# The gated feed-forward stage in three parts with block products, its weight remainders on VectorE; two dense products begin with four chunks

## The chip, the cores and the metric

The kernel runs on one core of a Trainium2 chip. The metric is the device time of one execution in microseconds (us), the median of several runs. The engines are TensorE (PE: matmuls; PEld: its weight loads), VectorE (DVE), ScalarE (ACT), GpSimd (POOL) and SyncE (SP), which only issues the loads and stores. Each engine works through its own list of instructions in order, and the engines wait for each other by semaphores.

## What is computed

Two transformer blocks on 512 tokens of width 1024, all in fp32. Shortened to the places the change touches:

```
x = x + nsa_mixer(rmsnorm(x))                        # first block
x = x + memory_cross_attention(rmsnorm(x), mem)
gate, val = split(rmsnorm(x) @ w_up)                 # w_up 1024 x 5632: 2816 gate and 2816 value channels
x = x + (silu(causal_dwconv(gate, 3 taps)) * val) @ w_down   # w_down 2816 x 1024: "FFN"
x = rmsnorm(x)                                       # end of the first block
h = rmsnorm(x)                                       # second block
qk = silu(causal_dwconv(h @ w_qk, 4 taps))           # 1024 channels: "ml_qk"
i, f = h @ w_if; v = h @ w_v; o = h @ w_o; ...       # gates (8 rows), "ml_v", "ml_o", two mixers, merge
x = x + merged @ w_out
x = x + square(relu(rmsnorm(x) @ w_up2)) @ w_down2   # width 4096: "MLP"
x = x + sigmoid(rmsnorm(x) @ w_gate) * (p @ w_proj)  # "ple_g"
return rmsnorm(x)
```

## The kernel before

Activations lie transposed in SBUF: `xt` holds x as 8 chunks of 128 channels by 512 tokens. Every large product is done as three products of rounded halves: `mm3` (its matmuls have line L801) multiplies the weights' high part with the input's high part, the high part with the input's remainder, and the weights' remainder with the input's high part. A dense output tile of 128 channels is therefore 8 chunks x 3 = 24 matmuls of 512 columns into one bank of PSUM.

Weights come in panels of 2048 columns (1 MB) into two slots of `ring`, loaded by SyncE as a slot becomes free. ScalarE rounds each half panel (128x1024) into `w_hi` (L1598), and GpSimd forms the remainder `w_lo` (L3221, helpers `low` and `low_slot`) for all phases but one. Phases and their panels are numbered in a table (`PAIR0`, `TILE0`, `PANEL0`).

**FFN.** It runs in two halves: 12 tiles up (`ffn_up_a`), their part of the down product (`ffn_down_a`), 10 tiles up (`ffn_up_b`), and theirs (`ffn_down_b`). For a tile TensorE makes 24 matmuls for the gate and 24 for the value. VectorE (`ffn_hidden`) scales the gate by the norm's factor, does the three taps, scales the value (L2679), multiplies both (L2682) and splits the product into two rounded parts (L2314, L2316). ScalarE applies silu. The down product (`product_down`) is dense: 8 outputs, 12 or 10 chunks each, three matmuls of 512 columns per chunk.

**Last quarter of the FFN and start of ml_qk.** As the last down product's tiles end, VectorE adds each to x (L2337), ScalarE rounds the next input's chunk (`h_hi`, L1666) and squares it (L1669), VectorE makes the remainder `h_lo` (L2339) and adds the squares to two sums of squares, `acc2` (weighted, L2345) and `acc` (L2347), chunk by chunk. ml_qk (`product_gained`) starts with seven chunks of its first tile, then sums the squares over the channels with `ones` matmuls (`token_sums`), does seven chunks of the second tile, spreads the norm factor over the partitions with `ident` matmuls (`spread_rows`), and then the rest. In between VectorE and ScalarE turn the sums into the factor `r_tok` (L2694 to L2702). After it VectorE takes the eight tiles: it scales each (L2710, `q_st`), does four taps (L2380, three times L2382), and ScalarE applies silu. Behind all eight, in VectorE's order, stands the write of the eight gate rows (L2726, `spare`). TensorE meanwhile goes on to ml_v, and in the midst of it stands `ml_forget`, a matmul on these rows, so that all behind it on TensorE waits for them.

**MLP.** It has the form that the FFN takes in the change. Four parts of eight tiles; after each, the part's share of the down product by two sets of seven block products: outputs and inner channels are halved, and tokens are halved to 256, and seven products of sums and differences of the blocks do the work of eight. A product is 2 output tiles x 4 chunks x 3 matmuls of 256 columns. VectorE makes the weight remainders there (L3040; GpSimd only those of the first four units), the sums of weight blocks (L3030), the combinations of the hidden chunks and their remainders (L2988 to L3011), and the additions to x (L3027).

**ple_g.** At the MLP's end the same chain of h_hi, h_lo (L3071) and squares (L3076, through one buffer `sqt`) feeds `ple_g`, which does seven chunks each of two tiles, the last chunks, the sums, and the rest.

## Time and profile before

| | before |
|---|---|
| median of three runs | 1807.95 us (1806.75 to 1808.19) |
| the profiled execution, and its span | 1808.13 us, 1806.4 us |
| granted TensorE clock | 0.998 of full |
| PE, DVE, ACT, POOL busy | 98%, 62%, 45%, 41% of the span |
| FFN, first tiles to the last down product | about 511 to 873 us of the span |
| ml_qk to the forget gate's matmul | 873 to 934 us |
| MLP's end, and the start of ple_g | 1746 us |

The span is the time between the first and the last instruction of the profiled execution; the rest of its time lies around it. Shares are averages over the whole span. A stretch where TensorE is busy from end to end can only be shortened by less work on TensorE; a wait there costs its full length.

### The profile page before, as it was taken

How to read it: one execution, taken by the hardware profiler on the slowest of the kernel's cores; microseconds unless marked ns; L12 is line 12 of the kernel's file. 1: busy time of each engine (PE TensorE's matmuls, PEld its weight loads, DVE VectorE, ACT ScalarE, POOL GpSimd, SP SyncE). 2: the span in 40 equal slices, each digit the busy share in tenths (PEclk: the TensorE clock that was granted, in tenths of full speed). 3: DMA queues.
4: the chain of work that ended last, by engine and by line, in shares of the span. 5: the costliest groups of instructions: out<-in, count | busy, mean ns of one | idle time of the engine just before them, and what ended most of it. 6: DMA issues, size and time to landing. Idle time of an engine off the chain costs nothing.

```text
span 1806.4 us, 25276 instructions
## 1 busy us (share of the span) xinstructions
PE 1777.0 (98%) x9378; PEld 1499.2 (83%) x9378; DVE 1111.9 (62%) x1536; ACT 808.0 (45%) x1436; POOL 742.5 (41%) x615
## 2 busy tenths in 40 slices
PE   9999999999999999999999999999999999999998
PEld 7887878888888888888877888887888898989896
DVE  6259997525568831886683221349564586867786
ACT  5357887444442222224435432369224444343443
POOL 5346866574444444444443554448554100000022
PEclk9999999999999999999999999999999999999999
DMA  5420000242122233224322122210222232323231
GB/s 191 148 94 24 25 1 25 93 176 82 47 94 94 103 122 123 93 93 141 115 72 92 47 94 93 93 47 25 105 94 93 93 95 93 117 82 120 74 102 68
DMA packets 33569, 161.78 MB, mean 90 GB/s; under 512 B 3520, under 2 KB 4032, under 8 KB 18752
## 3 DMA queue, kind: packets, MB, share of 16 engines
q1 hardware_dynamic: 33184, 158.89, 25.4%
q8 instruction: 63, 1.03, 0.2%
q10 hardware_dynamic: 288, 1.57, 0.2%
q14 instruction: 34, 0.28, 0.0%
HBM read 158.36 MB, written 2.10 MB: 89 GB/s over the span
## 4 chain that ended last, share of the span: by engine, by line
PE 91%; DVE 4%; ACT 3%; issue 2%; POOL 1%; DVEq 0%; ACTq 0%; POOLq 0%
PE psum L801 89%; PE psum L1075 2%; DVE h_lo L2550 1%; ACT q_st L1890 1%; DVE negmax L2557 1%; ACT h_hi L1903 0%; ACT spare_r L2141 0%; ACT tmp L2131 0%; DVE acc L3076 0%; ACT q_st L2131 0%; DVE big L3173 0%; PE psum L1413 0%; POOL q_st L3265 0%; DVE h_lo L3071 0%; PE psum L1307 0%
## 5 line engine op out<-in xcount | busy, mean ns | idle before, releaser
L3221 POOL TENSOR_TENSOR w_lo<-ring,w_hi_r 128x1024 fp32r<-128x1024 f32 (+2 forms) x196 | 468.9, 2414 | 843.4 <-ACT w_hi_r L1598 843.4
L801 PE MATMUL psum<-big_r,w_hi_r 128*128 128x256 f32 (+1 forms) x1952 | 471.5, 334 | 2.1 <-DVE big_r L3001 1.3
L801 PE MATMUL psum<-h_hi,w_hi_r 128*128 128x512 f32 (+1 forms) x1208 | 470.8, 391 | 2.1 <-DVE h_lo L3071 1.2
L801 PE MATMUL psum<-h_hi,w_lo 128*128 128x512 f32 (+1 forms) x1208 | 467.5, 389 | 0.0
L801 PE MATMUL psum<-h_lo,w_hi_r 128*128 128x512 f32 (+1 forms) x1208 | 467.3, 389 | 0.0
L801 PEld LDWEIGHTS psum<-big_r,w_hi_r 128*128 128x128 f32 x1952 | 333.8, 190 | 40.0 <-DVE big_r L3001 2.1
L801 PE MATMUL psum<-big_r,w_lo 128*128 128x256 f32 (+1 forms) x976 | 325.5, 333 | 0.0
L1598 ACT CAST w_hi_r<-ring 128x1024 fp32r<-128x1024 f32 x222 | 220.6, 1041 | 222.4 <-PE psum L801 213.5
L801 PEld LDWEIGHTS psum<-h_hi,w_hi_r 128*128 128x128 f32 x1208 | 227.7, 189 | 51.6 <-DVE h_lo L3071 2.6
L801 PEld LDWEIGHTS psum<-h_hi,w_lo 128*128 128x128 f32 x1208 | 227.4, 188 | 47.1
L801 PEld LDWEIGHTS psum<-h_lo,w_hi_r 128*128 128x128 f32 x1208 | 227.5, 188 | 45.9
L801 PEld LDWEIGHTS psum<-big_r,w_lo 128*128 128x128 f32 x976 | 185.3, 190 | 18.2
L3265 POOL TENSOR_SCALAR q_st<-q_st,coef,side 128x31 f32<-128x31 f32 (+4 forms) x192 | 100.9, 537 | 42.1 <-DVE coef L2571 41.6
L1701 ACT CAST w_hi_r<-ring 128x1024 fp32r<-128x1024 f32 x76 | 78.3, 1047 | 83.4 <-DVE ring L3030 31.6
L3040 DVE TENSOR_TENSOR w_lo<-ring,w_hi_r 128x1024 fp32r<-128x1024 f32 x72 | 87.7, 1218 | 0.0
L1973 ACT ACTIVATE o_acc<-tmp 128x512 f32<-128x512 f32 x22 | 13.9, 633 | 156.4 <-DVE tmp L2382 156.4
L3229 POOL TENSOR_TENSOR w_lo<-ring,w_hi_r 128x1024 fp32r<-128x1024 f32 (+1 forms) x24 | 54.8, 2303 | 45.2 <-ACT w_hi_r L1598 45.2
L1890 ACT ACTIVATE q_st<-psum,negmax 128x512 f32<-128x512 f32 (+3 forms) x128 | 67.0, 531 | 12.4 <-DVE negmax L2557 10.7
L1075 PE MATMUL psum<-ident,q_st 128*128 128x128 f32 (+1 forms) x384 | 60.2, 276 | 6.4 <-DVE h_lo L2550 4.6
L2382 DVE SCALAR_TENSOR_TENSOR tmp<-q_st,params,tmp 128x511 f32<-128x511 f32 (+2 forms) x68 | 61.3, 902 | 7.2 <-DVE tmp L2380 0.2
L801 PE MATMUL psum<-big_r 128*128 128x256 f32 (+3 forms) x288 | 65.2, 316 | 0.2 <-DVE q_st_r L2914 0.2
L2557 DVE TENSOR_REDUCE negmax<-psum 128x1 f32<-128x512 f32 (+4 forms) x104 | 60.1, 579 | 0.7
(396 smaller groups left out, 2595.5 us busy)
## 6 DMA issues: line engine op xcount, KB each, us to landing
ring<-in_panels SPq DMA_DIRECT2D x112, 1024.0 KB, 4.8
ring<-in_panels SPq DMA_DIRECT2D x56, 512.0 KB, 3.8
side<-in_panels SPq DMA_DIRECT2D x8, 512.0 KB, 4.8
w_hi<-in_panels SPq DMA_DIRECT2D x2, 1024.0 KB, 4.7
out<-big SPq DMA_DIRECT2D x8, 256.0 KB, 2.5
ring<-in_panels SPq DMA_DIRECT2D x4, 256.0 KB, 6.0
xt<-in_x SPq DMA_DIRECT2D x4, 256.0 KB, 4.8
xt<-in_x SPq DMA_DIRECT2D x2, 512.0 KB, 7.0
```

The lines of the kernel that those rows point to most:

```text
L801: return nc.tensor.matmul(o, l, r, start=start, stop=stop, **kw)
L1075: last = nc.tensor.transpose(psum[0:n, 4 + w % 2, c0:c0 + P], p[:, x * nk + k:x * nk + k + n], ident[:, :])
L1598: nc.scalar.copy(dst[:, p], ring[:, p]).then_inc(hi_done[j], 1)
L1701: nc.scalar.copy(w_hi[:, m_slot(u)], m_raw(b)).then_inc(m_hi, 1)
L1890: last = nc.scalar.activation(p[:, cs], s_[:, cs], ACT.Exp, bias=small(negmax, part)[:, x:x + 1], accum_out=small(total, part)[:, x:x + 1])
L2382: ins = V.scalar_tensor_tensor(out=o, in0=src, scalar=w, in1=o, op0=ALU.mult, op1=ALU.add)
L2550: V.tensor_tensor(nsa_block(1, part), psum[:, 4 + w % 2, 0:n].rearrange("p (k c) -> p k c", c=part["nh"] * P), plain(nsa_block(0, part)), ...
L2557: ins = V.tensor_reduce(small(negmax, part), s_, axis=AX_X, op=ALU.max, negate=True)
L3040: V.tensor_tensor(w_lo[:, m_slot(u)], m_raw(M_HOME[m_key(u)]), plain(w_hi[:, m_slot(u)]), ALU.subtract) \
L3221: g.tensor_tensor(w_lo[:, p], ring[:, p], plain(w_hi[:, p]), ALU.subtract) \
L3229: g.tensor_tensor(w_lo[:, p], ring[:, p], plain(w_hi[:, p]), ALU.subtract).then_inc(lo_done[j], 1)
L3265: last = g.tensor_scalar(p[:, cs], p[:, cs], small(coef, part)[:, x:x + 1], gates[:, 3 * head + part["br"]:3 * head + part["br"] + 1], ALU ...
```

## The change

The FFN takes the MLP's form. Its 22 tiles come in three parts of 8, 8 and 6 tiles (block halves of `kh` = 4, 4 and 3 chunks); weights are loaded and rounded in units of 128x1024 (44 up units; the down units of the third part have 768 columns). After each part two sets of seven block products follow, of 24 matmuls with 256 columns each (18 in the third part). ScalarE makes the casts and the first tap, VectorE the remainders of all weight units but the first four, the sums of weight blocks and the combinations. The MLP uses the same functions as before under new names.

`product_start` takes the place of `product_gained` for ml_qk and ple_g: four (ml_qk) or two (ple_g) tiles do their first four chunks, each in a bank of its own, then the first two tiles their last four; then come the sums, tile 2's rest, the spread and tile 3's rest. Squares go into eight buffers of their own (`m_square`), so that ScalarE doesn't wait for VectorE's additions. For ml_qk VectorE does all eight h_lo (`rest_of`) first and the sixteen additions of squares (`square_of`) after them; for ple_g they stay in turns for the first five chunks. ScalarE casts the first half of ml_qk's second pair of panels ahead of its copy of the norm factor.

```diff
+def block_parts():
...
+    for stage, per, halves in (("ffn", 2, (4, 4, 3)), ("mlp", 1, (4, 4, 4, 4))):
...
+            def product_start(name, norm_, early, banks, sums, spread):
+                def tile(n, ks):
+                    j, t = n // 2, n % 2
+                    if ks[0] == 0:
+                        weights_here(name, 0, j, t)
+                    for k in ks:
+                        if n == 0:
                             pe.wait_ge(gain_lo, KD * FRESH[norm_] + k + 1)
+                        last = mm3(bank(banks[n]), w(j * PANEL + (t * KD + k) * P), hk(k), k == 0, k == KD - 1)
+                    if ks[-1] == KD - 1:
+                        last.then_inc(tile_done, 1)
+                for n in range(early):
+                    tile(n, range(KD // 2))
+                for n in range(4):
+                    tile(n, range(KD // 2 if n < early else 0, KD))
+                    if n == 1:
+                        sums()
+                    if n == 2:
+                        spread()
...
+            def m_product(part, j, p):
...
+                m_weights(u)
+                for n in range(2):
+                    for k in range(kh):
+                        if n == 0 and j == 0:
+                            pe.wait_ge(m_comb_lo, 3 * (part["pair0"] + k) + (1, 1, 2, 3, 3, 3, 3)[p])
+                        wk, rk = w(M_SLOT[u] * SUB + (kh * n + k) * P), m_operand(combo, k)
+                        o = psum[:, m_bank(part, j, b), n * 256:(n + 1) * 256]
+                        mm(o, wk[0], rk[0], begins and n == k == 0, False, skip_group_check=True)
+                        mm(o, wk[0], rk[1], False, False, skip_group_check=True)
+                        last = mm(o, wk[1], rk[0], False, n == 1 and k == kh - 1, skip_group_check=True)
+                last.then_inc(m_done, 1)
...
+            def block_stage(stage, norm_, behind, sums, spread):
...
+                    for i in range(2 if part["opens"] else 0, part["n_up"]):
+                        u = up_unit(part, i)
+                        pe.wait_ge(m_evac, part["up0"] + i - 1)
+                        m_weights(u)
+                        for k in range(KD):
+                            last = m_tile(u, i % 2, k, k == 0, k == KD - 1)
+                        last.then_inc(m_done, 1)
                     for j in range(2):
+                        for p in range(MSET):
+                            m_product(part, j, p)
+                pe.wait_ge(m_evac, part["up0"] + part["n_up"])
...
-            product_gained("ffn_up_a", HALF["ffn_a"] // 2, "ffn", lambda: token_sums(3, acc),
-                           lambda: spread_rows(2, r_tok))
-            product_down("ffn_down_a", HALF["ffn_a"], SPLIT0["ffn_a"])
-            product("ffn_up_b", HALF["ffn_b"] // 2, hk)
-            product_down("ffn_down_b", HALF["ffn_b"], SPLIT0["ffn_b"])
+            block_stage("ffn", "ffn", "ml_qk", lambda: token_sums(3, acc), lambda: spread_rows(2, r_tok))
...
-            product_gained("ml_qk", 2, "mix2", lambda: token_sums(5, acc, acc2), spread_both)
+            product_start("ml_qk", "mix2", 4, ML_QK_BANKS, lambda: token_sums(5, acc, acc2), spread_both)
+            for n in range(4, KD):
+                j, t = n // 2 % 2, n % 2
+                weights_here("ml_qk", 1, j, t)
+                if n > 4:
+                    pe.wait_ge(evac[(n + 1) % 2], TILE0["ml_qk"] // 2 + (n - 3) // 2)
+                for k in range(KD):
+                    last = mm3(bank(ML_QK_BANKS[n]), w(j * PANEL + (t * KD + k) * P), hk(k), k == 0, k == KD - 1)
+                last.then_inc(tile_done, 1)
...
+                def chunk_of(n):
+                    act.wait_ge(m_read, M_BASE[stage] + (0, 0, 0, 0, 5, 5, 7, 7)[n])
+                    x = xt[:, n * S:(n + 1) * S]
+                    nc.scalar.activation(h_hi[:, n * S:(n + 1) * S], x, ACT.Copy, scale=gain[:, n:n + 1]).then_inc(gain_hi, 1)
+                    nc.scalar.activation(m_square(stage, n), x, ACT.Square).then_inc(gain_sq, 1)
+                last = down_unit(part, 1, 0)
+                for p in range(3):
+                    m_casts(last + p)
+                    chunk_of(p)
+                for p in range(2):
+                    act.wait_ge(m_done, last + 4 + p)
+                    hi(PAIR0[behind], 0, parts=(p,))
+                    if p == 0:
+                        chunk_of(3)
+                act.wait_ge(m_done, last + 6)
+                hi(PAIR0[behind], 1, parts=(0,))
+                chunk_of(4)
+                chunk_of(5)
+                chunk_of(6)
+                chunk_of(7)
+                act.wait_ge(m_done, last + MSET)
+                hi(PAIR0[behind], 1, parts=(1,))
...
+            block_stage("ffn", "mix2", gains[:, KD:2 * KD], "ml_qk")
...
+            wait_tile("ml_qk", 0, 1)
+            hi(PAIR0["ml_qk"] + 1, 0)
             take_row("mix2", 3)
-            with loop(act, 2) as i:
+            for i in range(2):
                 for j in range(2):
-                    wait_tile("ml_qk", i, 2 * j + 1)
-                    hi(PAIR0["ml_qk"] + 1 + i, j)
+                    if i or j:
+                        wait_tile("ml_qk", i, 2 * j + 1)
+                        hi(PAIR0["ml_qk"] + 1 + i, j)
...
+            def ffn_step(part, i):
+                if i % 2 == 0:
+                    gate_evacuate(part, i)
+                    m_low_tile(part, i // 2 - 1)
+                    m_sums_ahead(part, i)
+                    gate_taps(part, i)
+                    m_weights_low(up_unit(part, i))
+                else:
+                    value_evacuate(part, i)
+                    if i < part["n_up"] - 1:
+                        m_sums_ahead(part, i)
+                        m_weights_low(up_unit(part, i))
+                    value_gated(part, i)
+                    m_combine(part, i // 2)
...
+            def block_stage(stage, norm_, gain):
+                def rest_of(n):
+                    dve.wait_ge(gain_hi, KD * FRESH[norm_] + n + 1)
+                    V.scalar_tensor_tensor(out=h_lo[:, n * S:(n + 1) * S], in0=xc(n), scalar=gain[:, n:n + 1],
+                                           in1=plain(h_hi[:, n * S:(n + 1) * S]), op0=ALU.mult, op1=ALU.subtract) \
+                        .then_inc(gain_lo, 1)
+                def square_of(n):
+                    dve.wait_ge(gain_sq, KD * FRESH[norm_] + n + 1)
+                    dve.wait_ge(squares, SQ0[norm_] + SQS[norm_] * n)
+                    x = m_square(stage, n)
+                    if SQS[norm_] == 2:
+                        V.scalar_tensor_tensor(out=acc2, in0=x, scalar=gains[:, n:n + 1], in1=acc2, op0=ALU.mult,
+                                               op1=ALU.add).then_inc(squares, 1)
+                    V.tensor_tensor(acc[:, :], acc[:, :], x, ALU.add).then_inc(squares, 1)
...
+                for part in STAGE_PARTS[stage]:
+                    for i in range(part["n_up"]):
+                        (ffn_step if stage == "ffn" else mlp_step)(part, i)
+                    k = part["kh"] - 1
+                    m_low_second(part, k)
+                    m_weights_low(up_unit(part, part["n_up"] - 1))
+                    m_low_turned(part, k)
...
-            ffn_hidden("ffn_up_a", HALF["ffn_a"] // 2, 0)
-            residual("ffn_down_a", 4, 2)
-            ffn_hidden("ffn_up_b", HALF["ffn_b"] // 2, HALF["ffn_a"])
-            gained("ffn_down_b", 4, 2, "mix2", gains[:, KD:2 * KD])
+                        ending = part["ends"] and j == 1
+                        if ending:
+                            clear_acc()
+                            if SQS[norm_] == 2:
+                                step(V.memset(acc2, 0.0))
+                                settle()
+                        for p in range(MSET):
+                            m_add(part, j, p)
+                            if p == 0:
+                                m_sum_4(part, j)
+                            elif j == 0 and p == 3:
+                                m_sum_1(part, 1)
+                            elif j == 0 and p == 4:
+                                m_sum_3(part, 1)
+                            elif j == 0 and p == 6:
+                                m_sum_2(part, 1)
+                            if down_unit(part, j, p) + 3 < STAGE_END[stage]:
+                                m_weights_low(down_unit(part, j, p))
+                            if ending and 1 <= p < 6:
+                                rest_of(p - 1)
+                                if SQS[norm_] == 1:
+                                    square_of(p - 1)
+                for n in range(5, KD):
+                    rest_of(n)
+                for n in range(0 if SQS[norm_] == 2 else 5, KD):
+                    square_of(n)
+            block_stage("ffn", "mix2", gains[:, KD:2 * KD])
...
-            low(PAIR0["ca_out"] + 1, PAIR0["ffn_down_a"] - PAIR0["ca_out"] - 1)
-            low(PAIR0["ffn_down_a"], 4, (HALF["ffn_a"] * P, HALF["ffn_a"] * P))
-            low(PAIR0["ffn_up_b"], PAIR0["ffn_down_b"] - PAIR0["ffn_up_b"])
-            low(PAIR0["ffn_down_b"], 4, (HALF["ffn_b"] * P, HALF["ffn_b"] * P))
+            low(PAIR0["ca_out"] + 1, 1)
...
+            def m_first_lows(stage):
+                for u in sorted(M_BY_POOL):
+                    if M_BY_POOL[u] and M_KEY[u][0] == STAGE_PARTS[stage][0]["q"]:
+                        pool.wait_ge(m_hi, u + 1)
+                        g.tensor_tensor(w_lo[:, m_slot(u)], m_raw(M_HOME[M_KEY[u]]), plain(w_hi[:, m_slot(u)]),
+                                        ALU.subtract).then_inc(m_low[1], 1)
...
+            m_first_lows("ffn")
             low(PAIR0["ml_qk"], PAIR0["ml_o"] + 1 - PAIR0["ml_qk"])
```

VectorE at the end of the FFN before, one chunk (a body of the loop over two): `xt` is the residual, `o_acc` the weighted sum of squares.

```order
L2337 TENSOR_TENSOR xt<-psum,xt 128x512
L2338 REGISTER_ALU
L2339 ISA
L2339 SCALAR_TENSOR_TENSOR h_lo<-xt,gains,h_hi 128x512
L2343 ISA
L2345 ISA
L2345 SCALAR_TENSOR_TENSOR o_acc<-sqt,gains,o_acc 128x512
L2347 TENSOR_TENSOR acc<-acc,sqt 128x512
```

Each chunk's remainder is followed at once by its two additions of squares. The same engine and place in the changed kernel, the last four products of the last set (`spare` holds the squares):

```order
L2848 TENSOR_TENSOR w_lo<-side,w_hi_r 128x768
L2912 SCALAR_TENSOR_TENSOR h_lo<-xt,gains,h_hi 128x512
L2832 TENSOR_TENSOR xt<-psum,xt 128x2x256
L2912 SCALAR_TENSOR_TENSOR h_lo<-xt,gains,h_hi 128x512
L2832 TENSOR_TENSOR xt<-psum,xt 128x1024
L2912 SCALAR_TENSOR_TENSOR h_lo<-xt,gains,h_hi 128x512
L2832 TENSOR_TENSOR xt<-psum,xt 128x2x256
L2912 SCALAR_TENSOR_TENSOR h_lo<-xt,gains,h_hi 128x512 x3
L2921 SCALAR_TENSOR_TENSOR o_acc<-spare,gains,o_acc 128x512
L2923 TENSOR_TENSOR acc<-acc,spare 128x512
L2921 SCALAR_TENSOR_TENSOR o_acc<-spare,gains,o_acc 128x512
L2923 TENSOR_TENSOR acc<-acc,spare 128x512
```

Weight remainders (`w_lo`) now stand on VectorE between the additions to x, and the additions of squares stand in one block behind the last remainder `h_lo`; the pair shown comes eight times.

ScalarE between the sums and the second silu of ml_qk before (`r_final`, `r_tok`: roots for the two norm factors; `rstd`: the copy of the spread factor; `big`: silu's output):

```order
L1603 ACT_TABLE_LOAD
L1603 ACTIVATE r_final<-psum,eps 128x4
L1984 ACTIVATE r_tok<-var_93,eps 128x4
L1608 COPY rstd<-psum 128x512
L1987 UNCONDITIONAL_BRANCH
L1987 ISA
L1594 ISA
L1598 ACT_TABLE_LOAD
L1598 CAST w_hi_r<-ring 128x1024 x2
L1992 REGISTER_ALU
L1993 ISA
L1993 ACT_TABLE_LOAD
```

The cast of the next panel comes behind the copy of the factor, with a table load each for the two functions. In the changed kernel:

```order
L1653 CAST w_hi_r<-ring 128x1024
L1658 ACT_TABLE_LOAD
L1658 ACTIVATE r_final<-psum,eps 128x4
L2107 ACTIVATE r_tok<-var_93,eps 128x4
L1653 CAST w_hi_r<-ring 128x1024 x2
L1663 COPY rstd<-psum 128x512
L2119 ACT_TABLE_LOAD
L2119 ACTIVATE big<-tmp 128x512 x2
L1653 CAST w_hi_r<-ring 128x1024 x2
L2119 ACTIVATE big<-tmp 128x512 x2
```

Two halves of a panel's cast moved ahead of the copy, and the eight silu no longer run in a loop.

## Rows read from the trace of the kernel before

**Rows 1.** Windows: us, busy us of PE, PEld, DVE, ACT, POOL (instructions), clock, DMA share, GB/s.

```profile
511.20:872.70 361.50, 361.21 (x1602) 299.12 (x1601) 229.31 (x217) 108.67 (x123) 168.10 (x76) 1.00 0.30 108
872.70:934.30 61.60, 61.33 (x286) 48.25 (x286) 46.73 (x52) 23.66 (x28) 25.91 (x10) 1.00 0.29 103
1706.80:1746.20 39.40, 39.31 (x327) 39.31 (x328) 38.06 (x43) 20.02 (x25) 5.31 (x2) 1.00 0.30 102
```

**Rows 2.** Groups of TensorE instructions by form, 524.4 to 872.7 us: the FFN's down products.

```profile
L801 PE MATMUL psum<-big_r,w_hi_r 128*128 128x512 f32 x352 | 108.4, 389 | 0.0
L801 PE MATMUL psum<-big_r,w_lo 128*128 128x512 f32 x176 | 68.5, 389 | 0.0
```

**Rows 3.** Timeline, TensorE in the FFN: start, us, instruction; 30 starts from first to last.

```profile
791.16 0.39 PE L801 MATMUL psum<-h_hi,w_hi_r 128*128 128x512 f32 x1
...
797.96 0.39 PE L801 MATMUL psum<-h_hi,w_hi_r 128*128 128x512 f32 x1
```

**Rows 4.** Timeline, TensorE in the MLP's block products; 36 starts from first to last.

```profile
1484.32 0.40 PE L801 MATMUL psum<-big_r,w_hi_r 128*128 128x256 f32 x2
...
1488.64 0.40 PE L801 MATMUL psum<-big_r,w_hi_r 128*128 128x256 f32 x2
```

**Rows 5.** Timeline, TensorE at the start of ple_g.

```profile
1746.22 0.40 PE L801 MATMUL psum<-h_hi,w_hi_r 128*128 128x512 f32 x1
...
1759.31 0.95 PE L801 MATMUL psum<-ones,acc 128*128 128x1 f32 x8
```

**Rows 6.** Timeline, VectorE in the MLP's up products.

```profile
1520.99 0.68 DVE L3006 TENSOR_TENSOR big_r<-q_st,big_r 128x512 fp32r<-128x512 f32 x1
1521.59 0.95 DVE L3011 TENSOR_TENSOR big_r<-tmp,big_r 128x768 fp32r<-128x768 f32 x1
1522.46 1.22 DVE L3030 TENSOR_TENSOR ring<-ring 128x1024 f32<-128x1024 f32 x1
1523.60 1.22 DVE L3040 TENSOR_TENSOR w_lo<-ring,w_hi_r 128x1024 fp32r<-128x1024 f32 x1
```

**Rows 7.** Timeline, 872 to 936 us: the norm ahead of ml_qk, to the forget gate.

```profile
875.18 0.75 DVE L2339 SCALAR_TENSOR_TENSOR h_lo<-xt,gains,h_hi  x1 [0.94 <-ACT h_hi L1666]
...
876.52 0.68 DVE L2347 TENSOR_TENSOR acc<-acc,sqt 128x512 f32<-128x512 f32 x1
...
877.52 0.95 PE L801 MATMUL psum<-ones,acc 128*128 128x1 f32 x8
...
884.13 1.05 PE L801 MATMUL psum<-ident,r_tok 128*128 128x128 f32 x8
...
886.90 1.29 DVE L2710 TENSOR_TENSOR q_st<-psum,rstd 128x512 f32<-128x512 f32 x2 [4.18 <-PE psum L801]
...
931.25 0.67 DVE L2726 TENSOR_TENSOR spare<-psum,rstd 8x512 f32<-8x512 f32 x1
...
934.28 1.02 PE L801 MATMUL psum<-spare,ident 8*4 8x512 f32 x2
```

**Rows 8.** Timeline, VectorE and GpSimd, 898 to 911 us: ml_qk's taps.

```profile
898.94 0.69 DVE L2710 TENSOR_TENSOR q_st<-psum,rstd 128x512 f32<-128x512 f32 x1 [1.07 <-PE psum L801]
...
900.07 5.20 POOL L3221 TENSOR_TENSOR w_lo<-ring,w_hi_r 128x1024 fp32r<-128x1024 f32 x2 [4.85 <-ACT w_hi_r L1598]
...
906.71 0.69 DVE L2710 TENSOR_TENSOR q_st<-psum,rstd 128x512 f32<-128x512 f32 x1
...
910.25 0.69 DVE L2710 TENSOR_TENSOR q_st<-psum,rstd 128x512 f32<-128x512 f32 x1
```

**Rows 9.** VectorE's waits, 886.8 to 932 us: us in total, times, longest.

```profile
DVE q_st L2710 <- PE psum L801: 7.4, 4, 4.2
```

**Rows 10.** Timeline, VectorE and GpSimd at the MLP's end.

```profile
1740.89 5.95 POOL L3221 TENSOR_TENSOR w_lo<-ring,w_hi_r 128x1024 fp32r<-128x1024 f32 x2 [326.61 <-ACT w_hi_r L1598]
...
1741.67 0.68 DVE L3027 TENSOR_TENSOR xt<-psum,xt 128x512 f32<-128x512 f32 x1
...
1744.49 2.88 DVE L3076 TENSOR_TENSOR acc<-acc,sqt 128x512 f32<-128x512 f32 x1
```

824 lines of the change are left out of this document (385 added, 439 removed).

## The prediction

> **What bounds the kernel now.** I read the windows first, because a share over the whole span hides the stages. TensorE is busy 361.21 of 361.50 us in the FFN, 61.33 of 61.60 from ml_qk's start to the forget gate, and 39.31 of 39.40 in the MLP's last two sets, at full clock [rows 1]. So the kernel is TensorE's list of matmuls with few holes, and two things count: how many columns TensorE streams, and where another engine is late enough to open a hole. Next I read the timelines for the spacing of matmuls: 30 of 512 columns in 6.80 us are 0.2267 us each [rows 3]; 36 of 256 columns in 4.32 us are 0.120 each [rows 4], a little more than half. Last I read VectorE around the places where its results are waited for, since the change gives it work. VectorE is 63% busy in the FFN but 97% at the MLP's end (38.06 of 39.40) [rows 1], so the form the FFN takes leaves it little slack.
>
> **The down product.** 528 dense matmuls go [rows 2], 528 x 0.2267 = 119.7 us. In come 336 + 336 + 252 = 924 of 256 columns, 924 x 0.120 = 110.9 us. **Gain 8.8 us**, if nothing makes TensorE wait. The up products stay: 1056 matmuls of 512 columns.
>
> A rule of the Trainium skill speaks against this gain: "TensorE: Matmul & The Clock Gate", section "Back-to-back issue gap", gives a sustained spacing in streams of loads and matmuls of about 81 ns at 128 columns and 131 ns at 512. Between them I would estimate 98 ns at 256 columns, and by these the product would go from 69 to 90 us, a loss of 21. The trace disagrees with both of its figures' consequences: 226.7 and 120 ns [rows 3, 4].
>
> **ple_g's start.** From its first matmul to its sums are 13.09 us [rows 5] for 48 matmuls, 48 x 0.2267 = 10.88: 2.2 us of waits for h_lo, since the seventh chunk's remainder comes late behind the turns of squares. Now two tiles do four chunks first and VectorE makes the last three remainders ahead of the last squares. What is late next are those squares: three additions of 0.6 and one that GpSimd holds remain, and I leave 0.9 us. **Gain 1.3 us** (bounds 0 and 2.2).
>
> **VectorE's new work inside the FFN.** Prices from start to start: a 512-column operation 0.60, 768 columns 0.87, 1024 columns 1.14 [rows 6]; a remainder h_lo and the weighted sum together 1.34 [rows 7], so 0.67 each. For one FFN tile in the up stage: gate and value 1.2, two taps 1.5, the product 0.6, combinations and their remainders about 1.9 on average, two weight remainders 2.3: 7.5 us, and 9.8 where two sums of blocks fall in. TensorE needs 48 x 0.2267 = 10.88 for the tile. It covers them; without the cover a part's eight tiles would cost the overhang eight times. A set of the first two parts: seven additions 4.7, four sums 4.6, seven remainders 7.9, 17.2 us beside TensorE's 168 x 0.120 = 20.2. The MLP's sets are the like, and there TensorE loses 0.09 us [rows 1]. GpSimd does almost nothing in the FFN now, so nothing holds VectorE there. I count the first two parts at nothing (0 to 3 us if each change from up to down opens a hole).
>
> **The third part and ml_qk's start** is where the change can lose, because there VectorE's chain is longer than TensorE's. Let T be the end of the last up tile, S the sums of squares, F the forget gate.
>
> TensorE, T to S: 14 products of 18 matmuls, 30.24, and now 72 matmuls of ml_qk, 16.32: 46.6. S to F was 934.28 - 877.52 = 56.76 [rows 7] behind 21 matmuls of ml_qk; 51 more now stand ahead of the sums, so 56.76 - 51 x 0.2267 = 45.2. Together **91.8**.
>
> VectorE, T to S: the last tile's evacuation, product, combinations and remainders 4.65; the first set 7 additions 4.73, 4 sums 3.48, 7 remainders 6.09 (768 columns): 14.3; the end: two clears 1.0 (estimate), additions 4.73, a sum 0.87, 4 remainders 3.48, 8 h_lo 5.36, and eight pairs of squares of 0.67 + 0.60, 10.2: 25.6. With 1.0 for handoffs 45.6. In the old order the squares lay between the tiles of the down product, and only the last pair was open. S to the first scaled tile: before 9.38, but that ended with TensorE's first tile [rows 7]. Now the tile is long done; two tiles' ends and the spread matmuls (1.05) lie between, and I take 6.4. Then eight tiles at 3.54, the period without GpSimd [rows 8], 28.3, and the gate rows' write 0.67 behind them: sum **81.0**. That would be hidden.
>
> But GpSimd still makes ml_qk's and ml_v's remainders, and while it does, a VectorE operation that reads two buffers of SBUF is held: an addition of 0.6 took 2.88, whereas one that reads PSUM kept 0.68 [rows 10]. Among the taps, a period with two GpSimd operations is 7.77 instead of 3.54 [rows 8]: 2.1 us for each. On average over the old chain it was less: 931.25 - 886.90 = 44.35 [rows 7], less 28.3 of taps and 3.2 of waits for TensorE (7.4 - 4.2) [rows 9], leaves 12.85 for eight, 1.6 each. Four of ml_qk's first pair fall before S and seven more before the write, eleven in all: 81.0 + 11 x 1.6 = 98.6, or + 11 x 2.1 = 104.1. I placed the operations one after another, each GpSimd operation pushing what it meets: the last product ends 1.65 late, the sums come 18.9 instead of 16.3 after it, the write ends 49.2 after S instead of 45.2. That is a chain of **100.0, a loss of 8.2 us**, and I take it: it lies between both ends. In order, behind VectorE's taps stands the gate rows' write, and behind the forget matmul on TensorE stands the rest of ml_v, so the loss is not made up: TensorE is the bound afterwards too. ScalarE's cast moved ahead of the factor's copy belongs to this walk: it delays the copy by at most two casts, and brings GpSimd's next remainders to VectorE sooner.
>
> **Sum.** -8.8 - 1.3 + 8.2 = -1.9 us on the profiled execution's 1808.13: 1806.2. That execution lies 0.2 above the median, so against it 1806.1.
>
> **Rivals.**
> A. The chain is mostly hidden: GpSimd's remainders meet additions from PSUM (held not at all [rows 10]) and TensorE's waits. Bound: no loss, 1808.0 - 10.1 = 1797.9; with a third of the loss about 1800.6. For it: only operations with two SBUF inputs are held, and the seven additions of each set are not of that kind; against it: taps and squares all are. Chance 0.27.
> B. Slower: each of the eleven holds VectorE for its full length, 5.20 / 2 = 2.6 [rows 8]: chain 109.6, loss 17.8, +7.7: 1815.7. It decides from a chain of 105.5 on (91.8 + 10.1 + 3.6). For it: squares stand in one block just when GpSimd's first pair runs; against it: the old average of 1.6. Chance 0.12.
> The Trainium skill, "SBUF — State Buffer", section "SBUF: two separate sides", says that the loser of the shared port waits for the other's whole instruction. By that, rival B's price holds for whatever meets the start of a remainder; the held addition's 2.88 agrees [rows 10], the mean of 1.6 shows that not every one is met.
> C. VectorE bounds the FFN itself: a hole at each change from up to down, or a tile of more than 10.88. Three holes of 1 to 1.5 us on top of the sum: 1809.1 to 1810.6. Against it stands the MLP's 0.09 us. Chance 0.10.
> D. The spacing at 256 columns is worse here than in the MLP, so the down product gains nothing: equal from 0.1295 us (119.7 / 924), then 1814.9, and by the page's pair of spacings some 21 us are lost, 1837. The MLP's rows show 0.120 for the same instruction. Chance 0.01.
>
> **Chances and range.** My forecast (chain of 96 to 104, 1802.2 to 1810.2) has 0.50. 0.2% of 1807.95 is 3.6 us, about what a measurement can tell from no change. Faster by more (under 1804.3): A and about a quarter of the forecast's range, 0.39. Slower by more (over 1811.6): B and some of C, 0.16. Between: 0.45. The range from 1799.5 to 1812.0 leaves out the better half of A and most of B. The likeliest case's own range is 1802.2 to 1810.2.
>
> **What the profile after would show.** Down products at 0.120 per matmul and no h_lo or big_r waits over 1 us in the first two parts: the gain is right. Between the last up tile and the sums, TensorE waits for weight remainders or squares of 3 to 5 us in all; and one wait of about 4 at the start of ml_v or at the forget gate, released by VectorE's scaled tile or the gate rows: the loss is right. If these holes sum to under 3 us, A holds; over 13, B. I would be wrong in kind if the FFN's up tiles took longer than 10.88 us, or if the time after the forget gate changed.

## The result, and the profile after

The changed kernel takes 1810.87 us (median of 20 runs, 1807.34 to 1812.91) against 1807.91 for the kernel before in as many: ratio 1.0017, 95% interval 1.0011 to 1.0023. It is a little slower, where 1806.1 and a little faster was forecast. Its runs lie further apart than those before (1806.05 to 1808.35), and their mean granted clock is 0.994 to 0.997, the faster the run the higher, while the profiled run of before had 0.998. The profiled execution took 1812.91 us (span 1811.2), so it is at the slow end.

The windows of the changed kernel, in the columns of [rows 1]. The last row answers to the last there; the first begins 4.8 us further into the FFN's work than the first there, at the FFN's sums (the table below has both kernels from the sums on); those between cut the stretch from ml_qk's first matmul to just behind the forget gate:

```profile
515.10:865.50 350.40, 348.59 (x1977) 307.12 (x1976) 263.52 (x330) 142.17 (x174) 6.50 (x4) 1.00 0.30 97
865.50:886.00 20.50, 16.78 (x74) 13.24 (x72) 19.71 (x22) 7.22 (x11) 7.32 (x3) 1.00 0.30 102
886.00:892.80 6.80, 6.79 (x24) 6.12 (x25) 0.85 (x5) 2.45 (x4) 1.06 (x1) 0.51 0.01 2
892.80:936.80 44.00, 41.50 (x189) 31.46 (x188) 39.31 (x41) 12.57 (x16) 19.74 (x8) 1.00 0.27 93
936.80:943.60 6.80, 6.80 (x15) 4.42 (x16) 2.98 (x5) 4.66 (x6) 0.00 (x0) 0.54 0.05 19
1712.50:1751.90 39.40, 39.36 (x328) 39.36 (x329) 38.06 (x42) 21.70 (x28) 5.46 (x2) 1.00 0.28 100
```

The FFN has become shorter and the MLP's end is as it was. New are the two windows of 6.8 us in which TensorE is busy from end to end and the clock column says 0.51 and 0.54: half speed, 1.2 GHz. Below, such a stretch is called a fall (of the clock), and a wait on TensorE a hole. A busy share alone would not show this. TensorE's waits, first in the FFN (510 to 870 us), then from 870 to 940 us (us in total, times, longest):

```profile
PE psum L879 <- issue: 0.8, 1, 0.8
PE psum L879 <- DVE w_lo L2848: 0.6, 1, 0.6
PE psum L879 <- DVE xt L2832: 0.2, 1, 0.2
PE psum L879 <- DVE q_st L2738: 0.2, 1, 0.2
...
PE psum L879 <- DVE acc L2923: 2.9, 1, 2.9
PE psum L879 <- DVE spare L2994: 1.6, 1, 1.6
PE psum L879 <- issue: 0.9, 1, 0.9
PE psum L879 <- POOL w_lo L3347: 0.8, 1, 0.8
```

Before, both stretches had one wait of 0.3 each. The waits come where they were expected: VectorE's last square (`acc`) ahead of the sums, its eighth scaled tile at the start of ml_v ("issue" 0.9: the matmul at 926.71 below stands 0.1 behind the end of that operation), and its gate rows (`spare`). The same in TensorE's timeline, with the four places and what follows two of them:

```profile
874.65 0.50 PE L879 MATMUL psum<-h_hi,w_hi_r 128*128 128x512 f32 x1 [0.82 <-POOL w_lo L3347]
...
886.01 1.77 PE L879 MATMUL psum<-ones,acc 128*128 128x1 f32 x8 [2.90 <-DVE acc L2923]
...
889.92 0.63 PE L879 MATMUL psum<-h_lo,w_hi_r 128*128 128x512 f32 x1
890.35 0.63 PE L879 MATMUL psum<-h_hi,w_lo 128*128 128x512 f32 x1
...
926.71 0.47 PE L879 MATMUL psum<-w_hi_r,h_hi 128*128 128x512 f32 x1 [0.85 <-issue]
```

Behind the hole of 2.9 us the sums take 1.77 us where they took 0.95 before [rows 7], and matmuls of 512 columns come every 0.43 us instead of 0.2267 [rows 3]. The two rows of VectorE between which its chain through the taps lies, and one tile's taps with the two remainders of GpSimd that hold them (the same taps take 2.32 us where GpSimd is idle):

```profile
895.90 1.29 DVE L2978 TENSOR_TENSOR q_st<-psum,rstd 128x512 f32<-128x512 f32 x2 [4.76 <-PE psum L879]
...
915.85 6.36 DVE L2437 SCALAR_TENSOR_TENSOR tmp<-q_st,params,tmp 128x511 f32<-128x511 f32 x3
...
916.30 5.36 POOL L3347 TENSOR_TENSOR w_lo<-ring,w_hi_r 128x1024 fp32r<-128x1024 f32 x2 [5.78 <-ACT w_hi_r L1653]
...
936.07 0.67 DVE L2994 TENSOR_TENSOR spare<-psum,rstd 8x512 f32<-8x512 f32 x1
```

Where the 4.8 us between the spans lie, from the starts of the same instructions in both timelines (us; the columns after it belong to the experiments). "Squares" is ml_qk's first matmul to the sums, "norm" the sums to the first scaled tile, "taps" from there to the write of the gate rows, "to F" ml_qk's first matmul to the forget gate, "to MLP" the forget gate to the MLP's sums of squares:

| | before | after | fill_sums | fill_all | late_sums | late_both | early0 | dve_low | dve_low_sums | best2 |
|---|---|---|---|---|---|---|---|---|---|---|
| FFN's sums to ml_qk | 356.72 | 350.33 | 350.26 | 350.46 | 350.34 | 350.01 | 350.16 | 350.08 | 350.21 | 350.02 |
| squares | 4.76 | 20.54 | 20.51 | 20.52 | 20.53 | 20.52 | 20.60 | 20.52 | 20.52 | 20.53 |
| norm | 9.38 | 9.89 | 6.70 | 8.28 | 8.27 | 6.65 | 12.35 | 8.27 | 6.70 | 8.26 |
| taps | 44.35 | 40.17 | 40.99 | 40.15 | 40.14 | 40.98 | 40.14 | 34.44 | 35.26 | 34.44 |
| to F | 61.52 | 71.33 | 68.93 | 70.02 | 69.66 | 71.53 | 73.82 | 66.86 | 63.26 | 66.82 |
| to MLP | 476.71 | 479.82 | 479.77 | 476.74 | 476.70 | 474.02 | 476.68 | 476.69 | 476.65 | 477.66 |

The FFN gives 6.4 us; 9.8 are lost up to the forget gate, and 3.1 behind it, where the change touches nothing. ple_g's start (first matmul to sums) went from 13.09 to 12.12 us [rows 5], and the profiled execution began 0.9 us ahead in the stages that were not changed.

### The profile page after: what moved, and what is told of

It is laid out like the page before. It is cut to its first block, busy times and chain, and to the rows that moved or that the text cites. A ratio compares the mean times of both kernels' runs of the same rounds, so it can differ in the third digit from the quotient of the medians.

```text
span 1811.2 us, 25681 instructions
## 1 busy us (share of the span) xinstructions
PE 1774.6 (98%) x9774; PEld 1514.1 (84%) x9774; DVE 1166.6 (64%) x1668; ACT 843.2 (47%) x1493; POOL 584.8 (32%) x543
## 4 chain that ended last, share of the span: by engine, by line
PE 87%; DVE 6%; ACT 3%; issue 2%; POOL 1%; DMA 1%; SPq 0%; DVEq 0%; ACTq 0%
PE psum L879 84%; PE psum L1194 2%; DVE acc L2923 1%; DVE h_lo L2605 1%; DVE negmax L2612 1%; DMA xt<-in_x 0%; DVE h_lo L2912 0%; DVE xt L2832 0%; ACT q_st L2025 0%; DVE o_acc L2921 0%; DVE w_lo L2848 0%; POOL q_st L3391 0%; ACT spare_r L2267 0%; ACT tmp L2257 0%; ACT h_hi L2038 0%
## 5 line engine op out<-in xcount | busy, mean ns | idle before, releaser
L3347 POOL TENSOR_TENSOR w_lo<-ring,w_hi_r 128x1024 fp32r<-128x1024 f32 x120 | 301.2, 2532 | 992.2 <-ACT w_hi_r L1653 992.2
L879 PEld LDWEIGHTS psum<-big_r,w_hi_r 128*128 128x128 f32 x2216 | 364.0, 191 | 28.6 <-issue 3.2
L879 PE MATMUL psum<-big_r,w_lo 128*128 128x256 f32 (+1 forms) x1108 | 344.1, 311 | 0.0
L1750 ACT CAST w_hi_r<-ring 128x1024 fp32r<-128x1024 f32 (+1 forms) x153 | 155.0, 1031 | 165.6 <-PE psum L879 64.8
L879 PEld LDWEIGHTS psum<-big_r,w_lo 128*128 128x128 f32 x1108 | 211.4, 191 | 11.5
L1653 ACT CAST w_hi_r<-ring 128x1024 fp32r<-128x1024 f32 (+1 forms) x146 | 144.7, 1036 | 138.0 <-PE psum L879 127.2
L2848 DVE TENSOR_TENSOR w_lo<-ring,w_hi_r 128x1024 fp32r<-128x1024 f32 (+1 forms) x145 | 173.5, 1197 | 0.6 <-ACT w_hi_r L1750 0.6
L2832 DVE TENSOR_TENSOR xt<-psum,xt 128x512 f32<-128x512 f32 (+1 forms) x98 | 74.9, 764 | 28.6 <-PE psum L879 28.5
L2605 DVE TENSOR_TENSOR h_lo<-psum,h_hi 128x512 fp32r<-128x512 f32 (+1 forms) x88 | 55.6, 633 | 7.7 <-ACT h_hi L2038 6.3
```

Source lines behind the costliest of these rows:

```text
L879: return nc.tensor.matmul(o, l, r, start=start, stop=stop, **kw)
L1653: nc.scalar.copy(dst[:, p], ring[:, p]).then_inc(hi_done[j], 1)
L1750: nc.scalar.copy(w_hi[:, m_slot(u)], m_raw(b, m_columns(key))).then_inc(m_hi, 1)
L2605: V.tensor_tensor(nsa_block(1, part), psum[:, 4 + w % 2, 0:n].rearrange("p (k c) -> p k c", c=part["nh"] * P), plain(nsa_block(0, part)), ...
L2832: V.tensor_tensor(x, y, x, ALU.add).then_inc(m_read, 1)
L2848: V.tensor_tensor(w_lo[:, m_slot(x)], m_raw(M_HOME[M_KEY[x]], m_columns(M_KEY[x])), plain(w_hi[:, m_slot(x)]), ALU.subtract).then_inc(m_lo ...
```

## The experiments

Each kernel is compared with the kernel before on the same chip; that kernel's median was 1806.3 to 1807.6 in these sessions, so ratios say more than differences to 1810.87. One execution of each kernel was profiled, and the executions of one kernel differ in time and mean clock: a fall in one trace need not be in every execution.

**Theories.** A: each hole on TensorE costs its length, and the longer ones in addition a stretch at half clock behind them. B: a hole costs its length alone, and the clock falls for another reason. H, beside these: the taps are long because GpSimd's remainders hold VectorE.

**fill_sums.** Twelve matmuls without use where TensorE waits for the squares:

```diff
                     if n == 1:
+                        if name == "ml_qk":
+                            for _ in range(12):
+                                mm(bank(3), w(0)[0], hk(0)[0], True, True)
                         sums()
```

> The changed kernel with twelve extra matmuls of 512 columns (12 x 0.2267 = 2.7 us) on TensorE just ahead of the sums of ml_qk, where its profile shows a wait of 2.9 us; nobody reads their output. They hide nothing: the sums still wait for VectorE's last square. My theory (A): the hole costs its length, and on top of it the fall of the granted clock to 0.5 that follows it (about 6.8 us at half speed, so 3.4 us). Then the sums come at the same time, the first fall is gone, and the time is about 3 us below the changed kernel's 1810.9: about 1807.5. Rival (B): the clock falls there whatever TensorE does ahead of the sums; then the time stays at 1810 to 1811.5 and the clock still falls near the sums.

1810.34 us (ratio 1.0015, 1.0006 to 1.0024). In the profile the first fall is gone, the norm takes 6.70 instead of 9.89 and the forget gate comes 2.4 us earlier; but the wait ahead of ml_v grew from 0.9 to 1.7 and the second fall stayed ("to MLP" 479.77). By the median that is B's time, by the trace A's mechanism for one of two falls. That called for all three places.

**fill_all.** The same and seven such matmuls each ahead of ml_v and of the forget gate:

```diff
+                for _ in range(7):
+                    mm(bank(3), h_hi[:, 0:P], h_hi[:, 0:S], True, True)
                 pe.wait_ge(ml["if"], 1)
...
+            for _ in range(7):
+                mm(bank(3), h_hi[:, 0:P], h_hi[:, 0:S], True, True)
             product_tokens("ml_v", 1, htok, 4, between=ml_forget)
```

> The changed kernel with matmuls whose output nobody reads in three places where TensorE waits: twelve ahead of the sums, seven (1.6 us) ahead of ml_v and seven ahead of the forget gate. VectorE's chain and so the forget gate's time stay as in the run with filled sums. Theory A: the second fall of the clock and its 3.1 us from the forget gate to the MLP go too: 1806.5 to 1808, where the waits are still all paid for by their length, which is what was predicted for the changed kernel (1806.1). Rival B: the second fall has another cause (the short matmuls of the gates, which stream 8 rows): 1810.3, as with the sums alone filled.

1807.88 us (ratio 1.0005, 0.9996 to 1.0014). "To MLP" is 476.74, as before the change. No wait became shorter: 26 matmuls of no use take their place. So what the holes cost beyond their length is 2 to 3 us (2.2 by the ratios, 1.0017 against 1.0005; 3.0 by the medians), and A holds for them. Not all went: the profiled execution still had 3.4 us at half clock behind the sums, where TensorE had waited 0.2:

```profile
889.40:892.80 3.40, 3.40 (x10) 2.67 (x9) 0.34 (x2) 2.05 (x3) 2.22 (x1) 0.50 0.00 0
```

That fall is not explained by a hole.

**before_hole, before_hole_fill.** The disputed cost by itself, in the kernel before: five clears on VectorE delay the sums; the second kernel fills the gap (the loop of twelve stands in it alone).

```diff
             gained("ffn_down_b", 4, 2, "mix2", gains[:, KD:2 * KD])
+            for _ in range(4):
+                step(V.memset(tmp[:, 0:S], 0.0))
+                settle()
+            V.memset(tmp[:, 0:S], 0.0).then_inc(hole, 1)
...
+            def sums_behind():
+                for _ in range(12):
+                    mm(bank(3), w(0)[0], hk(0)[0], True, True)
+                pe.wait_ge(hole, 1)
+                token_sums(5, acc, acc2)
```

> The kernel before with a hole made by hand: five clears of an unused row on VectorE (0.49 each, 0.66 from start to start where the trace after shows two) stand behind the last square, and the sums of ml_qk on TensorE wait for the last. Nothing else is changed. TensorE should stand still for about 2.9 us, as in the changed kernel. Theory A (the clock's fall belongs to the hole): +2.9 and a fall to 0.5 behind it, and what it costs, 2 to 3.4 us more, since the chain behind the sums is TensorE's here: 1812 to 1814 against before's 1807 to 1808. Rival B (a hole costs its length alone): 1810 to 1811, and no fall of the clock near 880 us.

> The same hole in the kernel before, with twelve matmuls of 512 columns in it, whose output nobody reads (12 x 0.2267 = 2.7 us). Theory A: the length is still lost, the fall of the clock is not there: 1810 to 1811, 2 to 3 us below the run with the hole left open. Rival B: the same time as with the hole open. If neither fills nor hole shows more than 1809, VectorE's clears were shorter than I take them.

1813.88 us with the hole (1.0036, 1.0022 to 1.0049), 1811.03 filled (1.0023, 1.0014 to 1.0032). The hole in TensorE's timeline, and windows over it and behind it, of the first kernel, then the window behind the place in the second:

```profile
880.28 1.87 PE L802 MATMUL psum<-ones,acc 128*128 128x1 f32 x8 [2.75 <-DVE tmp L2700]
...
877.50:880.30 2.80, 0.05 (x2) 0.02 (x1) 2.03 (x5) 1.07 (x1) 2.80 (x2) 0.98 0.02 6
880.30:887.10 6.80, 6.80 (x24) 6.13 (x25) 0.84 (x5) 0.56 (x2) 1.27 (x1) 0.51 0.47 154
```

```profile
880.00:887.00 7.00, 7.00 (x32) 5.93 (x33) 0.84 (x5) 0.56 (x2) 1.25 (x1) 0.76 0.44 150
```

A hole of 2.75 us makes 6.3 us of 1807.59 in a kernel that has nothing else of the change. With the gap filled the same stretch ran at 0.76 on average instead of 0.51. That is 3.4 us of half clock instead of 6.8, so in these two executions half of the fall went with the hole. (The intervals of the two ratios overlap; the times alone would not separate the two kernels.) What the other half belongs to is not shown: the kernel before has the same sums without a hole and its profiled execution has no fall there.

**late_sums, late_forget, late_both.** Useful work instead: the sums of ml_qk behind tile 2 instead of tile 1, the forget gate one chunk later, or both.

```diff
-                    if n == 1:
+                    if n == 1 + (name == "ml_qk"):
                         sums()
-                    if n == 2:
+                    if n == 2 + (name == "ml_qk"):
                         spread()
...
-                if k != 2:
+                if k != 3:
                     return
                 pe.wait_ge(ml["if"], 1)
```

> The changed kernel with the sums of ml_qk one tile later (behind tile 2's rest, the spread behind tile 3's): 12 matmuls, 2.7 us of useful work, fill the first hole. VectorE's chain is the same, so by its length alone nothing is won: what is not waited for at the sums is waited for at the forget gate. Theory A (holes and the clock's falls behind them): hole and fall at the sums gone, the wait at the forget gate 2 to 3 us longer, its fall remains: 1807 to 1809. Rival B (only the sum of waits counts, the clock's falls are not tied to them): 1810.9, as the changed kernel.

> The changed kernel with the forget gate's matmul one chunk (12 matmuls, 2.7 us) later in ml_v. The hole of 1.65 us ahead of it should be gone, since the gate rows are ready by then. Theory A: with the hole its fall of the clock goes as well, 1.65 + 3.4 us at most: about 1806 to 1807. Rival B: only the 1.65 us: 1809.2. Rival C: the gate's chain on VectorE and ScalarE behind it (13 us in the changed kernel) is then late for ml_v's second part, and the hole moves there: 1810 to 1811.

> Both: sums one tile later and the forget gate one chunk later. VectorE's chain may now end 2.7 us later before TensorE waits at the forget gate. Theory A: of 8.1 us of holes from the last up tile to the forget gate some 5 remain, with no fall of the clock or one: 1802 to 1805, faster than before. Rival B: two holes' lengths less, 1807 to 1809.

1808.15 (1.0004, 0.9995 to 1.0014), 1808.05 (1.0008, 0.9999 to 1.0017) and 1808.78 us (1.0010, 1.0001 to 1.0019). late_sums came at A's time, but not in A's way. The squares end at the same 20.53 us and the hole at the sums is gone, yet a fall of 3.4 us lies behind them; the longest hole that is left, 2.2 us, stands at the start of ml_v with another fall behind it, and the forget gate has none, so "to MLP" is back at 476.70. Its windows:

```profile
888.30:891.70 3.40, 3.40 (x10) 2.66 (x9) 0.55 (x4) 2.18 (x3) 1.81 (x1) 0.50 0.00 0
925.80:929.20 3.40, 3.40 (x10) 2.63 (x9) 3.33 (x3) 0.58 (x1) 3.40 (x2) 0.50 0.00 0
```

late_forget lies between A and B, and its profile (of its slowest run) shows what C said: a wait of 2.0 us for `q_st` in the gates' chain, in ml_v's second part, and a fall there. late_both missed A and lies in the range given for B: at 1808.78 nothing is gained over either, because the wait for the last tile at the start of ml_v (2.2 us) now ends last. Moving TensorE's work about only moves the hole, as long as VectorE's chain is the longer.

**early0.** ml_qk without the four-chunk start: 48 matmuls ahead of the sums instead of 72.

```diff
-            product_start("ml_qk", "mix2", 4, ML_QK_BANKS, lambda: token_sums(5, acc, acc2), spread_both)
+            product_start("ml_qk", "mix2", 0, ML_QK_BANKS, lambda: token_sums(5, acc, acc2), spread_both)
```

> The changed kernel with the first two tiles of ml_qk done whole ahead of the sums and none of tiles 2 and 3, so 48 matmuls ahead of the sums instead of 72. Theory E (the four-chunk start moves 24 matmuls, 5.4 us, out of the way, and that is its worth): 1814 to 1817. Theory A (VectorE's chain sets the sums and the gate rows wherever TensorE's matmuls stand): the sums come at the same time behind the first matmul of ml_qk (20.5 us), behind a hole of some 8 us instead of 2.9; the 24 matmuls then fill what were the holes at ml_v and at the forget gate, so that only one fall of the clock is left: 1809 to 1813, close to the changed kernel's 1810.9.

1812.76 us (1.0034, 1.0021 to 1.0046). Its waits from 864 to 940 us:

```profile
PE psum L879 <- DVE acc L2923: 5.6, 1, 5.6
PE psum L879 <- DVE h_lo L2912: 1.8, 1, 1.8
```

The sums come after the same 20.60 us, and the holes at ml_v and the forget gate are gone, so A's account of the chain stands and E's 1814 or more does not come. But two falls are in the trace where A had one left: 6.8 us behind the hole at the sums, and 3.4 us behind the wait of 1.8 for h_lo, in the midst of matmuls of 512 columns. The ratio is 0.17% above that of the change, though the intervals overlap a little. So the four-chunk start is worth about 3 us here by the medians, and since "to F" and "to MLP" together are 0.6 us shorter than after in the two profiled executions, how much of the 3 is clock is open.

**dve_low.** The remainders of three half pairs on VectorE instead of GpSimd, and ScalarE's cast of the first of them ahead of the first silu:

```diff
+            wait_tile("ml_qk", 0, 3)
+            hi(PAIR0["ml_qk"] + 1, 1)
...
-                    if i or j:
+                    if i:
...
-            low(PAIR0["ml_qk"], PAIR0["ml_o"] + 1 - PAIR0["ml_qk"])
+            low(PAIR0["ml_qk"], 1)
+            low_slot(PAIR0["ml_qk"] + 1, 0)
+            low(PAIR0["ml_v"] + 1, PAIR0["ml_o"] - PAIR0["ml_v"])
...
                 qk_taps(n)
+                if n in (0, 4, 6):
+                    slot_low(PAIR0["ml_qk"] + 1 + (n > 0), n != 4)
```

> The changed kernel, with the weight remainders of three half pairs (ml_qk's second pair, slot 1; ml_v's first pair) made by VectorE behind the taps of tiles 0, 4 and 6 instead of by GpSimd; ScalarE's cast of the first of them moved ahead of the first silu. Theory H (GpSimd holds VectorE's taps 2.1 us for each remainder, while VectorE makes one in 1.14): the chain from the first scaled tile to the gate rows goes from 40.2 to 28.3 + 6 x 1.14 = 35.2 us, the holes at the start of ml_v and at the forget gate (2.5 us) vanish, and the fall behind them with its 3 us: about 1805 to 1807, against the changed kernel's 1810.9. Rival: VectorE's own remainders cost it as much as the holds: 1810 to 1811.

1807.13 us (0.9998, 0.9989 to 1.0007). The taps went from 40.17 to 34.44 us and the waits at ml_v and at the forget gate are gone: H holds. The hole of 2.9 us at the sums stays, and half the clock for 3.4 us behind it.

**dve_low_late, dve_low_sums.** The same with the sums behind tile 2, with and without the later forget gate.

> The same and the sums one tile later, the forget gate one chunk later. Then neither the sums nor the forget gate should wait: of the holes from the last up tile to the forget gate only those for weight remainders are left, some 1.5 to 2.5 us, and no fall of the clock. The sum is then 1807.9 - 10.1 + 2 to 4: 1799 to 1802. If theory A or H is wrong it stays above 1805.

> VectorE's remainders and the sums one tile later, the forget gate where the changed kernel has it. The gate rows were written 42 us behind the sums in the run with both, the forget gate would be reached at about 42.5: a hole of at most 0.5 us there. Theory A: within 0.5 us of the run with the forget gate moved as well, 1801 to 1803: the sums and the remainders are what counts. Rival: the forget gate's place counts by itself: 1804 or more.

1801.86 us (0.9975, 0.9966 to 0.9984) and 1802.06 us (0.9972, 0.9962 to 0.9983): both beat the kernel before and the change, and the forget gate's place counts for nothing. Neither half does it alone: late_sums has 1.0004, dve_low 0.9998. The windows of dve_low_sums from ml_qk's first matmul to the forget gate, its waits there, and a VectorE remainder and the gate rows:

```profile
864.70:885.20 20.50, 19.50 (x86) 15.49 (x84) 19.30 (x22) 7.63 (x11) 7.31 (x3) 1.00 0.30 102
885.20:892.00 6.80, 6.78 (x45) 6.08 (x46) 0.95 (x6) 3.50 (x6) 2.59 (x2) 1.00 0.01 2
892.00:927.90 35.90, 35.73 (x156) 26.55 (x156) 34.53 (x47) 11.54 (x15) 2.12 (x1) 1.00 0.32 108
...
PE psum L879 <- POOL w_lo L3357: 0.8, 1, 0.8
PE psum L879 <- DVE acc L2925: 0.2, 1, 0.2
PE psum L879 <- issue: 0.2, 1, 0.2
...
912.94 2.35 DVE L2992 TENSOR_TENSOR w_lo<-ring,w_hi_r 128x1024 fp32r<-128x1024 f32 x2
...
927.16 0.67 DVE L3004 TENSOR_TENSOR spare<-psum,rstd 8x512 f32<-8x512 f32 x1
```

TensorE waits 1.2 us in all, and the clock stays at 1.00 through the place where it fell to 0.51.

**best2.** dve_low_late, and ScalarE's cast for tile 3 ahead of the last two chunks of h_hi; TensorE then waits ahead of tile 3 for VectorE's last addition.

```diff
+                        if name == "ml_qk" and n == 3:
+                            pe.wait_ge(m_read, M_BASE["ffn"] + MSET)
...
                 chunk_of(5)
+                if stage == "ffn":
+                    act.wait_ge(m_done, last + MSET)
+                    hi(PAIR0[behind], 1, parts=(1,))
                 chunk_of(6)
                 chunk_of(7)
-                act.wait_ge(m_done, last + MSET)
-                hi(PAIR0[behind], 1, parts=(1,))
+                if stage != "ffn":
+                    act.wait_ge(m_done, last + MSET)
+                    hi(PAIR0[behind], 1, parts=(1,))
```

> VectorE's remainders, the sums and the forget gate later, and ScalarE's cast of tile 3's weights ahead of the last two chunks of h_hi, where ScalarE stood idle 0.7 us for VectorE's last addition. GpSimd's remainder for tile 3 is then ready ahead of TensorE, its wait of 0.8 us goes, and it holds VectorE's remainders instead of its squares. Theory A: 0.8 to 1.5 us below the run without it, 1800.5 to 1801.3. Rival: the hold only moves, and the sums come as late as before: 1801.9.

1804.63 us (0.9988, 0.9979 to 0.9997), 0.13% slower than without it: a miss. Its waits from 864 to 960 us:

```profile
PE psum L879 <- DVE q_st L3030: 2.0, 1, 2.0
PE psum L879 <- DVE acc L2931: 1.3, 1, 1.3
```

The wait of 0.8 for GpSimd is gone, but the sums come after the same 20.53 us, so TensorE waits 1.3 there in one piece, the norm takes 8.26 instead of 6.69 at a lower clock, and the gates' chain is late for ml_v's second part. The rival had the mechanism (the sums no earlier), but not the time, 1801.9: TensorE now waits 3.3 us instead of 1.2, with a fall of 3.4 us behind each of the two waits.

## Why the prediction was wrong

The measured 1810.87 lies inside the range that was given, but above the kernel before, where a time below it was forecast.

**The step that failed** is the one from the chain to the loss, in "The third part and ml_qk's start": "a chain of 100.0, a loss of 8.2 us". It prices a hole at its length, with TensorE "at full clock" ever after, as read from [rows 1]; among the rivals none had the clock. Here a wait in a stretch where TensorE is busy cost more than its full length. In the profiled execution the two falls cost 2.4 us up to the forget gate (71.33 against 68.93 where the first is filled) and 3.1 behind it (479.82 against 476.71). They are 5.5 of the 6.8 us between 1806.1 and 1812.91, and by fill_all 2 to 3 of the 4.8 in the median. Without them the change stands level with the kernel before, which is where fill_all lies; the rest of the difference is sizes, below. The second fall is also the sign that the prediction itself named for being wrong in kind: the time after the forget gate changed.

The Trainium skill, "TensorE: Matmul & The Clock Gate", section "HAM oscillation — how this bites in real kernels", says that matmuls behind a wait for data can start at the low clock and pay for it at each such wait. The trace agrees: 0.43 us a matmul behind the hole, 0.2267 ahead of it; here even a hole of 1.65 us had a fall behind it, ahead of the forget gate, while one of 1.67 us ahead of ml_v in fill_sums had none.

**What was right.** The chain, nearly. Where no fall disturbs it (fill_sums) the norm took 6.70 us (6.4 taken), and the way from ml_qk's first matmul to the forget gate 68.93 us; 18.9 + 49.2 = 68.1 was the hand walk's. From the last up tile to the forget gate that run took 934.74 - 833.15 = 101.6 us, where the chain was put at 100.0. The holes came at the places named: in the third part 0.82 + 0.62 + 0.22 = 1.7 us by the list of waits (1.65 said), from there to the sums 0.82 + 2.90 = 3.7 (2.6 said), behind the sums 0.85 + 1.65 = 2.5 (4.0 said, and more of it appears once the first fall is gone: 3.3). That is 7.9 in all where 8.2 was said; the sum is closer than its parts, which is luck. GpSimd's hold among the taps was 4.0 us for a pair (6.36 against 2.32), 4.2 taken; [rows 8] gave it, and dve_low confirms it by taking it away.

**Sizes that were off.** The pairs of squares came every 1.46 us (the trace has them at 0.67 and 0.79) instead of 1.27, since each weighted sum waits a little for the one ahead: the squares end 20.5 us behind ml_qk's first matmul, not 18.9. The FFN gave 6.4 us where 8.8 less the third part's 1.65 was reckoned. All of what is missing lies in the third part: from its first down product to ml_qk TensorE took 865.47 - 832.74 = 32.73 us, 2.5 over its 30.24, since behind each of its three waits the matmuls come a little later still than the wait says. The gain of 8.8 itself came whole (6.4 + 2.5), and the first two parts cost nothing, as counted. ple_g's start gave 0.97 of 1.3, with 0.5 left waiting for the squares. The down products are as predicted: 924 matmuls, and no wait above 0.8 among them; behind their two rows stand the start of the third part's products and its three waits in TensorE's timeline:

```profile
L879 PE MATMUL psum<-big_r,w_hi_r 128*128 128x256 f32 x616 | 111.5, 283 | 1.7 <-issue 0.8 <-DVE w_lo L2848 0.6 <-DVE xt L2832 0.2
L879 PE MATMUL psum<-big_r,w_lo 128*128 128x256 f32 x308 | 87.1, 283 | 0.0
...
832.74 0.40 PE L879 MATMUL psum<-big_r,w_hi_r 128*128 128x256 f32 x2
...
840.32 0.48 PE L879 MATMUL psum<-big_r,w_hi_r 128*128 128x256 f32 x2 [0.82 <-issue]
...
856.28 0.47 PE L879 MATMUL psum<-big_r,w_hi_r 128*128 128x256 f32 x2 [0.62 <-DVE w_lo L2848]
...
861.05 0.51 PE L879 MATMUL psum<-big_r,w_hi_r 128*128 128x256 f32 x2 [0.22 <-DVE xt L2832]
```

**Rivals.** A (hidden chain) is out: 7.9 us of holes were there. B (each hold its full length) is out by the taps' 40.2 us, which are 28.3 and three pairs of 4.0. C is out: TensorE had no wait above 0.2 us in the first two parts. D is out by the rows above (its 1837 is a slip: 8.8 and 21.4 on top of 1806.1 are 1836).

Open is why the changed kernel's runs differ so much (1807.34 to 1812.91). Their clock says that some have less of the falls than others; only one was profiled.

## What to carry to other kernels

When a change lengthens another engine's chain past TensorE's, count the holes, and then read the granted clock behind each one in windows of some microseconds: here a hole of 2.75 us cost 6.3. As long as the other chain is the longer, shifting TensorE's work about such a hole moves it; the gain came when the chain was made shorter as well, here by taking weight remainders off GpSimd, where each held VectorE 2 us, and giving them to VectorE, which needs 1.14. best2, a single comparison, speaks for several short waits inside a dense stretch rather than one ahead of small matmuls.

## What the hardware showed that was not expected

From ml_qk's start to the gates' chain, ten holes of 1.3 to 5.6 us ahead of the sums or of the gates' matmuls, which are small, stand in the profiled executions, and behind each the granted clock fell to half, for 3.4 or 6.8 us. Of holes ahead of matmuls of 512 columns, those of 1.0, 1.6 and 1.7 us had no fall behind them, one of 1.8 and two of 2.2 had one of 3.4. A hole's length alone does not decide: far from this place the changed kernel's execution has one of 1.56 us ahead of small matmuls with no fall behind it.

```profile
299.29 0.60 PE L1194 MATMUL psum<-ident,q_st 128*31 128x128 f32 x4 [1.56 <-POOL q_st L3391]
```

What a fall at the sums costs is in the row "norm": 6.65 to 6.70 us without one, 8.26 to 8.28 with one of 3.4 us, 9.89 with one of 6.8. A dense filling made the falls rarer or shorter, but did not always prevent them: three executions (fill_all, before_hole_fill, late_sums) have a fall of 3.4 us behind the sums with no hole above 0.2 there, and four others with the same place filled (fill_sums, late_both, dve_low_late, dve_low_sums) have none. What decides between these stays open.

Giving VectorE more work of its own (six remainders, 6.8 us) made its chain 4.9 to 5.7 us shorter, because the same work on GpSimd had held it longer than that.
